# Loading and splitting the first x and the first weights in quarters, on two queues

### What does this kernel compute?

```python
def rms_norm(x, gain):
    return x * lax.rsqrt(jnp.mean(x * x, axis=-1, keepdims=True) + EPS) * gain

h = rms_norm(x, norm_in)
proj = jnp.einsum('bsd,de->bse', h, w_in)              # w_in: 1024 x 9216
u_a, v_a, z_a, q_b, k_b, v_b, z_b, gate_a, gate_b = jnp.split(proj, SPLIT_POINTS, axis=-1)
v_a = rms_norm(gelu(v_a), norm_v)
y_a = chunked_spatial_gating(gelu(u_a), v_a, w_s, b_s) * silu(z_a)
# 8 heads of 128; A[t,s] = sigmoid(z_ts) * prod_{s<j<t} (1 - sigmoid(z_tj))
y_b = stick_breaking_attention(heads(q_b), heads(k_b), heads(v_b)) * silu(z_b)
merged = sigmoid(gate_a) * (y_a @ w_o_gmlp) + sigmoid(gate_b) * (y_b @ w_o_sb)
return rms_norm(x + merged @ w_out, norm_final)
```

### What does the change do?

ScalarE issues the core's number, the gains and all loads of the first four weights; SyncE issues x alone, its first piece in two halves. The first two weights lie as a pair in memory, both weights' columns side by side for each k slice, and are loaded and split in four quarters of 256 KB. TensorE waits per k slice of x and per quarter of the pair. GpSimd takes two of the four squares. In the first run the two k jobs alternate by quarters, and the sums of squares come after two v tiles instead of ahead of them. Warm-up matmuls go from nine to five. V weights of pair cores are laid out in pairs everywhere, so a vv matmul reads 256 contiguous columns for each half. `split_x`, `rest_of_x` and their waits count by k slice.

```diff
-WARM_MATMULS = 9
+FIRST_SPLITS = PARTS + 2
+POOL_SQUARES = [1, 2]
+WARM_MATMULS = 5
...
+def squared(eng, s, c):
+    if c in POOL_SQUARES:
+        eng.wait_ge(s.pool_squared, POOL_SQUARES.index(c) + 1)
+    else:
+        eng.wait_ge(s.act_squared, c + 1 - sum(x < c for x in POOL_SQUARES))
+def staged(c):
+    return CHUNK_K * (c + 1) if c < PARTS else PARTS * CHUNK_K + c - PARTS + 1
...
                 if t == 0:
-                    ev += v[1] + v[2] + x[1] + scaled + v[3] + read[0] + read[1] + x[2] + read[2] + read[3]
+                    ev += v[2] + x[1] + scaled + v[3] + read[0] + read[1] + x[2] + read[2] + read[3]
...
-def load_first(sp, first, s, x_parts, w_first, gains):
+def load_first_x(sp, first, s, x_parts):
+    for c, place in enumerate(first.x_raw):
+        if c == 0:
+            sp.dma_start(place[:, 0:CW], x_parts[c][:, 0:CW]).then_inc(s.first_x_loaded, 16)
+            sp.dma_start(place[:, CW:], x_parts[c][:, CW:]).then_inc(s.x_loaded[c], 16)
+        else:
+            sp.dma_start(place, x_parts[c]).then_inc(s.x_loaded[c], 16)
+def load_first_weights(act, first, s, w_first):
 
     def load_weight(w):
-        sp.dma_start(first.weights[w], w_first[w].rearrange("p (k c) -> p k c", k=KT)).then_inc(s.w_loaded[f"raw{w}"], 16)
-    sp.dma_start(first.gains, gains).then_inc(s.gains_loaded, 16)
-    for c, place in enumerate(first.x_raw):
-        sp.dma_start(place, x_parts[c]).then_inc(s.x_loaded[c], 16)
-        if c < 2:
-            load_weight(c)
+        act.dma_start(first.weights[w], w_first[w].rearrange("p (k c) -> p k c", k=KT)).then_inc(s.w_loaded[f"raw{w}"], 16)
+    def load_weight_parts(c):
+        part = w_first[c // 2][:, c % 2 * CW:(c % 2 + 1) * CW].rearrange("p (k c) -> p k c", k=CHUNK_K)
+        act.dma_start(first.weight_parts[c], part).then_inc(s.first_w_loaded[c], 16)
+    for c in range(PARTS):
...
+    def split_parts(c):
+        act.wait_ge(s.first_w_loaded[c], 16)
+        act.activation(first.w_hi_parts[c], first.weight_parts[c], ACT.Copy).then_inc(s.w_hi_done, 1)
     def split_x(c):
-        act.wait_ge(s.x_loaded[c], 16)
         for k in range(CHUNK_K):
-            ins = act.activation(first.x_hi[:, c * CHUNK_K + k], by_tile(first.x_raw[c][:, k * CW:(k + 1) * CW]), ACT.Copy,
-                                 scale=first.gain_in[:, c * CHUNK_K + k:c * CHUNK_K + k + 1])
-        ins.then_inc(s.x_hi_done, 1)
+            if (c, k) == (0, 0):
+                act.wait_ge(s.first_x_loaded, 16)
+            elif c == 0 or k == 0:
+                act.wait_ge(s.x_loaded[c], 16)
+            act.activation(first.x_hi[:, c * CHUNK_K + k], by_tile(first.x_raw[c][:, k * CW:(k + 1) * CW]), ACT.Copy,
+                           scale=first.gain_in[:, c * CHUNK_K + k:c * CHUNK_K + k + 1]).then_inc(s.x_hi_done, 1)
 
     def square(c):
         if c == PARTS - 1:
@@ -758,49 +794,51 @@
         act.activation(place, first.x_raw[c], ACT.Square).then_inc(s.act_squared, 1)
 
     act.wait_ge(s.gains_loaded, 16)
+    split_parts(0)
     split_x(0)
-    split(0)
+    split_parts(1)
     square(0)
     split_x(1)
-    split(1)
-    square(1)
+    split_parts(2)
     split_x(2)
-    square(2)
+    split_parts(3)
     split_x(3)
+    square(3)
...
 def rest_of_first(dve, first, s):
 
     def rest_of_x(c):
-        dve.wait_ge(s.x_hi_done, c + 1)
         for k in range(CHUNK_K):
             at = c * CHUNK_K + k
-            ins = dve.scalar_tensor_tensor(first.x_lo[:, at], by_tile(first.x_raw[c][:, k * CW:(k + 1) * CW]),
-                                           first.gain_in[:, at:at + 1], first.x_hi[:, at].bitcast(F32), ALU.mult, ALU.subtract)
-        ins.then_inc(s.x_lo_done, 1)
+            dve.wait_ge(s.x_hi_done, at + 1)
+            dve.scalar_tensor_tensor(first.x_lo[:, at], by_tile(first.x_raw[c][:, k * CW:(k + 1) * CW]), first.gain_in[:, at:at + 1],
+                                     first.x_hi[:, at].bitcast(F32), ALU.mult, ALU.subtract).then_inc(s.x_lo_done, 1)
+    def rest_of_parts(c):
+        dve.wait_ge(s.w_hi_done, c + 1)
+        dve.tensor_tensor(first.w_lo_parts[c], first.weight_parts[c], first.w_hi_parts[c].bitcast(F32), ALU.subtract).then_inc(s.w_lo_first, 1)
 
     def rest_of_weight(w):
-        dve.wait_ge(s.w_hi_done, w + 1)
+        dve.wait_ge(s.w_hi_done, PARTS + w - 1)
         dve.tensor_tensor(first.w_lo[w], first.weights[w], first.w_hi[w].bitcast(F32), ALU.subtract).then_inc(s.w_lo_first, 1)
 
     def add_square(c):
-        dve.wait_ge(s.act_squared, c + 1)
+        squared(dve, s, c)
         if c > 1:
             dve.wait_ge(s.squares_added, c - 1)
+        else:
+            squared(dve, s, 0)
         dve.tensor_tensor(first.sum, first.sum, first.squares[(c - 1) % 2], ALU.add).then_inc(s.squares_added, 1)
 
-    rest_of_x(0)
-    rest_of_weight(0)
-    rest_of_x(1)
-    rest_of_weight(1)
+    for c in range(PARTS):
+        rest_of_parts(c)
+        rest_of_x(c)
     add_square(1)
-    rest_of_x(2)
+    rest_of_weight(2)
     add_square(2)
-    rest_of_x(3)
-    rest_of_weight(2)
     rest_of_weight(3)
     add_square(3)
...
+def square_first(pool, first, s):
+    for c in POOL_SQUARES:
+        pool.wait_ge(s.x_loaded[c], 16)
+        pool.tensor_tensor(first.squares[(c - 1) % 2], first.x_raw[c], first.x_raw[c], ALU.mult).then_inc(s.pool_squared, 1)
...
@@ -1413,23 +1457,32 @@
         if part == 0:
             if plan.bank_before[j] is not None:
                 bank_free(plan.bank_before[j])
+            if kind == "vv":
+                weight_ready(j, w - 1)
+            elif w > 1:
+                weight_ready(j, w)
+        if kind == "vv" and part == PARTS // 2:
             weight_ready(j, w)
-        if kind == "k" and i == 0:
-            pe.wait_ge(s.x_lo_done, plan.runs.index(run) * PARTS + part + 1)
+        if w < 2 and run == plan.runs[0]:
+            pe.wait_ge(s.w_lo_first, part + 1)
+        if kind == "k" and i == 0 and run != plan.runs[0]:
+            pe.wait_ge(s.x_lo_done, staged(plan.runs.index(run) * PARTS + part))
         per = KT // PARTS
         for k in range(part * per, (part + 1) * per):
             start, stop = k == 0, k == KT - 1
+            if kind == "k" and i == 0 and run == plan.runs[0]:
+                pe.wait_ge(s.x_lo_done, k + 1)
             if kind == "vv":
-                pair = slice(plan.slot_of[w] - 1, plan.slot_of[w] + 1)
+                both = m.ring_pairs[:, :, plan.slot_of[w] // 2, k]
                 x_hi, x_lo = (x[:, k, run[0]] for x in (m.x_hi, m.x_lo))
-                halves = m.job_bank[j].rearrange("p (h s c) -> p h s c", h=2, s=2)
+                halves = m.job_bank[j].rearrange("p (h c) -> p h c", h=2)
                 if stop:
-                    pe.matmul(halves[:, 0], x_lo, m.ring_hi[:, pair, k], start=False, stop=False)
-                ins = pe.matmul(halves, x_hi, m.ring_both[:, :, pair, k], start=start, stop=stop)
+                    pe.matmul(halves[:, 0], x_lo, both[:, 1], start=False, stop=False)
+                ins = pe.matmul(halves, x_hi, both, start=start, stop=stop)
                 if not stop:
-                    pe.matmul(halves[:, 0], x_lo, m.ring_hi[:, pair, k], start=False, stop=False)
+                    pe.matmul(halves[:, 0], x_lo, both[:, 1], start=False, stop=False)
             elif split:
-                w_hi, w_lo = (x[plan.slot_of[w]][:, k] for x in (m.w_hi, m.w_lo))
+                w_hi, w_lo = (x[w if w < 2 else plan.slot_of[w]][:, k] for x in ((m.pair_hi, m.pair_lo) if w < 2 else (m.w_hi, m.w_lo)))
...
         @block.sync
         def _(sp):
-            sp.dma_start(core_sb[0:1, 0:1], core_id).then_inc(s.core_loaded, 16)
-            load_first(sp, first, s, x_parts, w_first, gains)
+            load_first_x(sp, first, s, x_parts)
             choose(sp, "sp", own_core(sp), lambda plan, m: sync_program(sp, plan, m, s, first, x_parts, x_rows, w_all, gain_row, w_s, b_s, out))
 
         @block.gpsimd
         def _(pool):
             pool.memset(warm[:, :], 0.0).then_inc(s.warm_set, 1)
             set_consts(pool, first, s)
+            square_first(pool, first, s)
             choose(pool, "pool", own_core(pool), lambda plan, m: gpsimd_program(pool, plan, m, s))
 
         @block.scalar
         def _(act):
+            act.dma_start(core_sb[0:1, 0:1], core_id).then_inc(s.core_loaded, 16)
+            act.dma_start(first.gains, gains).then_inc(s.gains_loaded, 16)
+            load_first_weights(act, first, s, w_first)
...
+    def pairs(w):
+        n = len(w) // 2
+        return w.reshape(n, 2, P, KT, P).transpose(0, 2, 3, 1, 4).reshape(n, P, 2, KT * P).transpose(0, 2, 1, 3).reshape(2 * n, P, KT * P)
+    w_paired = w_all.copy()
+    w_paired[V:V + HEADS] = pairs(w_all[V:V + HEADS])
+    w_of = [w_paired if Plan(core).pair else w_all for core in range(CORES)]
```

More of the change, by code:

```diff
@@ L222, in x_phase @@
             order = [(p, j) for p in range(PARTS) for j in jobs]
-            if t == 0:
-                order[1], order[2] = order[2], order[1]
```

(93 more changed lines are left out.)

### What does the profiler show before the change?

One profiled execution on the slowest core, in us unless ns is written; L12 is line 12 of the kernel. 1 busy time (PEld: TensorE's weight loads), 2 busy tenths in 40 slices (PEclk: granted clock), 3 DMA queues, 4 the chain that ended last, 5 costly groups with the idle time before them and its releaser, 6 DMA issues.

```text
span 635.9 us, 8797 instructions; the slowest of 8 cores (595.4 to 635.9 us)
## 1 busy us (share of the span) xinstructions
PE 623.2 (98%) x3556; PEld 535.0 (84%) x3556; DVE 278.0 (44%) x433; ACT 225.8 (36%) x354; POOL 147.7 (23%) x140
## 2 busy tenths in 40 slices
PE   8899999999999999999999999999999999999995
PEld 4788897797988888888888788899899998888884
DVE  3767243634222313232231433247438576536662
ACT  6546224313122202132210322236565366543432
POOL 0000007524230211440030501010018994000000
PEclk9999999999999999999999999999999999999998
DMA  8640013001200101110012020076554555566631
GB/s 243 230 131 1 0 68 133 0 27 42 67 0 2 67 1 66 33 35 1 17 51 67 0 68 1 1 256 224 186 190 146 174 185 196 197 189 218 222 99 66
DMA packets 18514, 62.00 MB, mean 98 GB/s; under 512 B 2082, under 2 KB 3106, under 8 KB 18466
## 3 DMA queue, kind: packets, MB, share of 16 engines
q1 hardware_dynamic: 18178, 60.84, 29.3%
q10 hardware_dynamic: 288, 0.52, 0.2%
HBM read 60.31 MB, written 1.05 MB: 96 GB/s over the span
## 4 chain that ended last, share of the span: by engine, by line
PE 94%; DMA 2%; issue 1%; ACT 1%; DVE 1%; POOL 1%; SPq 0%; POOLq 0%; ACTq 0%
PE bank L1428 16%; PE bank L1435 13%; PE bank L1437 13%; PE bank L1436 13%; PE bank L1430 7%; PE bank L1391 5%; PE bank L1393 5%; PE bank L1392 5%; PE bank L1501 4%; PE bank L1476 4%; PE bank L1484 2%; DMA first_x_raw<-x_parts 1%; PE bank L1357 1%; PE bank L1359 1%; PE bank L1358 1%
## 5 line engine op out<-in xcount | busy, mean ns | idle before, releaser
L1428 PE MATMUL bank<-first_w_r,first_x_r 128*128 128x512 f32 x448 | 160.6, 408 | 0.0
L1435 PE MATMUL bank<-first_x_r,first_w_r 128*128 128x256 f32 (+1 forms) x416 | 147.3, 354 | 2.2 <-POOL first_w_r L1027 1.1
L1437 PE MATMUL bank<-first_x_r,first_w_r 128*128 128x256 f32 (+1 forms) x416 | 138.6, 333 | 1.6 <-issue 1.6
L1436 PE MATMUL bank<-first_x_r,first_w_r 128*128 128x256 f32 (+1 forms) x416 | 138.4, 333 | 0.0
L1430 PE MATMUL bank<-first_w_r,first_x_r 128*128 128x256 f32 x392 | 109.9, 280 | 0.0
L1428 PEld LDWEIGHTS bank<-first_w_r,first_x_r 128*128 128x128 f32 x448 | 81.1, 188 | 16.8 <-issue 2.1
L1435 PEld LDWEIGHTS bank<-first_x_r,first_w_r 128*128 128x128 f32 x416 | 79.0, 190 | 14.0 <-issue 5.2
L1436 PEld LDWEIGHTS bank<-first_x_r,first_w_r 128*128 128x128 f32 x416 | 79.0, 190 | 10.4 <-issue 3.6
L1437 PEld LDWEIGHTS bank<-first_x_r,first_w_r 128*128 128x128 f32 x416 | 78.9, 190 | 9.9 <-issue 2.0
L926 ACT ACTIVATE core_a<-bank 128x512 f32<-128x512 f32 (+2 forms) x40 | 19.7, 491 | 171.9 <-PE bank L1476 171.9
L1430 PEld LDWEIGHTS bank<-first_w_r,first_x_r 128*128 128x128 f32 x392 | 74.1, 189 | 4.3 <-issue 2.2
(11 more groups left out here) (164 smaller groups left out, 952.9 us busy)
## 6 DMA issues: line engine op xcount, KB each, us to landing
first_raw<-w_all SPq DMA_DIRECT2D x56, 512.0 KB, 3.8
core_raw<-w_all SPq DMA_DIRECT2D x36, 512.0 KB, 3.9
core_x_raw<-x_parts SPq DMA_DIRECT2D x8, 512.0 KB, 8.2
first_x_raw<-x_parts SPq DMA_DIRECT2D x4, 512.0 KB, 9.2
first_raw<-w_first SPq DMA_DIRECT2D x4, 512.0 KB, 10.4
core_x_raw<-x_parts SPq DMA_DIRECT2D x4, 256.0 KB, 3.6
core_u<-x_rows SPq DMA_DIRECT2D x2, 512.0 KB, 5.3
core_w_s<-w_s SPq DMA_DIRECT2D x1, 512.0 KB, 7.2
```

Of the source, the lines that this page charges most:

```text
L1428: ins = pe.matmul(halves, x_hi, m.ring_both[:, :, pair, k], start=start, stop=stop)
L1435: pe.matmul(place, w_hi, hi, start=start, stop=False)
L1436: pe.matmul(place, w_hi, lo, start=False, stop=False)
L1437: ins = pe.matmul(place, w_lo, hi, start=False, stop=stop)
```

### How fast was the old version?

| what | value |
|---|---|
| time, median of 3 runs | 637.95 us (637.48 to 642.33) |
| profiled execution, its own time | 637.68 us |
| span of core 2 (slowest) | 635.9 us |
| spans of cores 7, 0, 4, 3 | 631.7, 629.4, 615.9, 614.8 us |
| spans of cores 6, 1, 5 | 603.5, 602.3, 595.4 us |
| PE busy, core 2 | 623.2 us, 98% |
| DVE, ACT, POOL busy, core 2 | 278.0, 225.8, 147.7 us |
| granted TensorE clock, core 2 | 0.997 of full speed |

### Faster or slower?

The kernel needs nearly the same time, 0.47% more.

The changed kernel is slower: its time is 1.0047 of before (95% interval 1.0025 to 1.0069), about 641 us against 637.95. Its profiled execution took 639.88 us (before 637.68). In five of its seven executions a die had a lower granted clock (median of all seven: 651.98 us); they are left out of the ratio.

A forecast was written before the change was run, and what follows sets the result against it. TensorE, busy 98% of the span, was taken as the bound, so only the head's gain counts: k jobs 5.4 us earlier, less about 0.9 us, net 4.5 us from 637.95 us, giving 633.4 us, range 631.0 to 636.3 us.

The forecast's parts named there:

- What the head (all that comes ahead of the second run's sums of squares) gives or takes reaches the end: Whole span: TensorE, busy 98% with almost no idle time after the head, passes the head's gain to the end; nothing else can.
- TensorE starts near 8.5 us: Head: ScalarE ready near 6.4 us, then splits of 0.55 and 0.66 and VectorE's 0.7; first real matmul 3.0 us earlier.
- An earlier start ends the k jobs (the first 48 real matmuls) as much earlier (5.4 us): First run: four quarters of 2.75 us with about 0.4 us of waiting end near 19.9 us, instead of near 25.3.
- return of this stall: Head, TensorE: a stall like the 1.61 us one without a releaser may return; part of the 0.9 us taken off.
- Late sums cost little: First run: sums two tiles later leave the root barely ahead of its use; shares about 0.9 us with weight races and stall.
- the sum: Whole kernel: k jobs 5.4 us earlier, about 0.9 us taken off, net gain 4.5 us from 637.95 us.
- The strongest way to the other side: Head: ScalarE's transfers delay TensorE to 11 us, late third weight and sums stall 3 us: 640 us; no separate chance given.

### Why was the prediction wrong?

The forecast was 4.5 us faster, 633.4 us; measured were 0.47% slower, about 641 us.

- **What the head (all that comes ahead of the second run's sums of squares) gives or takes reaches the end: right on the slowest core, core 2, not on all.** In nine kernels, whose second sums start between 48.86 and 55.87 us on core 2, the rest of its span is 586.7 to 587.4 us. On core 0 the second sums came 6.3 us later than before and the span grew by 0.1 us.
- **TensorE starts near 8.5 us: wrong, it was 12.56 (before 11.53).** I took a quarter weight and half an x piece to land first. ScalarE's eight issues took 5.0 us, which made it ready at 7.34 us instead of 6.4, and the first quarter landed only at 10.31 us, behind 1 MB of x. The second queue brought no bandwidth: 192 GB/s in the first 10 us against 200 before, 330 against 316 in the next 10. From 9 to 12 us the two queues moved about the same number of packets, 194 of x and 199 of weights, but 0.72 MB against 0.37, as a weight quarter has 2 KB per partition and a later x piece 4 KB. The Trainium skill, "DMA: Bandwidth & Descriptors", section "Queues, rings and completion order", says that SyncE and ScalarE each own a row of rings on the same 16 engines, which serve the rows in turn by packets; the trace agrees with its near equal counts. With x held back the quarter landed by 8.02 us, on one queue by 7.31; with two queues alone on the kernel before (on another chip), the first weight landed at 13.40 us on that core instead of 8.49. The 12 KB of gains stood ahead of the quarter on ScalarE's queue, and that queue moved 0.02 MB from 3 to 6 us; how much of the delay is theirs was not tried. Nor is an early landing enough: on one queue the operands were ready near 9.3 us and TensorE started at 11.22, for a reason that stays open.
- **An earlier start ends the k jobs (the first 48 real matmuls) as much earlier (5.4 us): wrong.** On core 2, and on none of the other seven, TensorE stands at one place of its program until about 18 us, with nothing shown that it waits for. Before it stood to 18.17 us after 17 real matmuls; changed, to 18.41 after 14, which left 34 that end near 26.2 us, 0.9 us later than before. On one queue it started 1.34 us earlier and stood to 17.85, again after 14: 0.56 us of the 1.34 were left. With the sums after one tile too, it started 1.71 us earlier and stood to 17.44: 0.97 us were left. By these two pairs 4.06 us of earlier start would have given an estimated 1.7 to 2.3 us over the changed kernel; such a start was not reached in any run. With seven warm-ups TensorE stood after 10 and with nine after 6, to 19.3 and 19.67 us. A warm-up shows as two matmuls and two weight loads, a real matmul as one of each, so two more warm-ups took the place of four real ones: in the kernels of the changed form the stop is at a count of instructions (24 matmul records; in the kernel before, another program, 35). I had called a return of this stall a small risk. That the next block of TensorE's instructions arrives late, behind 4 MB of data, fits these counts, but no run took it away, and the instruction packets in the transfer view do not bear it out: they come at such times on cores without a stop too. It is argued, not shown.
- **Late sums cost little (I took off 0.9 us for this and other things): under-sized.** They cost 1.44 us of TensorE's time, the largest single part of the 2.2 us by which core 2 got longer. The changed program puts them behind two v tiles, and VectorE then does two x pieces before it frees the bank. They could not simply stand first again: the squares are added by 29.1 us instead of 23.9, since VectorE takes all rests first and ScalarE's last square, and with it the third and fourth weight, waits for VectorE's first addition (20.49 us). With the sums after one tile on one queue the wait was gone, the second sums came at 49.55 us instead of 50.87, 0.9 us of it by the sums, and the core took 636.7 us instead of 637.8.
- **The clock and GpSimd were not in the sum.** Behind the pause of 4.36 us the clock was at its lower level, 1.2 GHz: eight matmuls came 0.43 us apart instead of 0.23, 1.7 us in all, and the mean grant from 10 to 20 us was 0.83 against 1.00 before. Part of this only shortened the stop, which was 0.83 us instead of 1.61. While GpSimd squared, one rest of a weight quarter took VectorE 1.63 us instead of 0.69 on core 2, and on one queue the rests of one x piece took 4.03 us, 1.41 once all squares were on ScalarE. The Trainium skill, "SBUF — State Buffer", section "SBUF: two separate sides", has VectorE with two SBUF inputs and a GpSimd operation that reads SBUF exclude one another for a whole instruction; the trace agrees, as that 1.63 us rest ended at 15.37 us, 0.55 us after GpSimd's square.

The main cause of the measured outcome, 2.2 us more on core 2: the late sums added a wait of 1.44 us, and the k jobs ended 0.9 us later, as TensorE started 1.03 us later (the first weight quarter landed at 10.31 us) and ran eight matmuls at the lower clock, while the stop near 18 us and a pause got shorter. The gain did not come because TensorE started at 12.56 us instead of 8.5; the stop would have taken part of an earlier start, as it did with 0.78 of 1.34 us. The strongest way to the other side that I named, late transfers and late sums, 640 us, is close to what happened.

### What carries over to other kernels?

Before you pull a start forward, follow the same engine to its next idle stretch: if one has no releaser and ends at about the same time whatever comes ahead of it, part of an earlier start ends there, and filler work ahead of it can push real work behind it. A second queue is no second bandwidth, and a transfer cut into shorter rows got a smaller share beside longer ones. First operands in one queue in order of use landed earlier here, which alone made nothing faster. When squares or other side work go later, see which buffer their reader frees last.

### What did the runs show of the hardware that was not expected?

- TensorE's stop on core 2 is at a count of instructions: 14, 10 and 6 real matmuls with five, seven and nine warm-ups, to 17.4 to 19.7 us. The other seven cores have none. One instruction packet in the transfer view of the changed kernel, 17 to 18 us, took 5.7% of the 16 engines' time in that microsecond:

```profile
q1 hardware_dynamic: 66, 0.26, 74.1%
q10 hardware_dynamic: 18, 0.06, 17.1%
q14 instruction: 1, 0.01, 5.7%
```

  Such a packet does not settle the cause: core 3, without a stop, shows one between 18.0 and 18.5 us, and with seven warm-ups and all squares on ScalarE the last one ahead of TensorE's return at 19.28 us came between 17.0 and 17.5.

- Two queues side by side moved packets by turns and not bytes: 194 and 199 packets, 0.72 and 0.37 MB, from 9 to 12 us of the changed kernel.
- A transfer of 12 KB (the gains) that is issued beside the large ones held ScalarE until 7.31 us on one queue, though it was issued at 1.39; alone at the head of its queue it took 1.8 us before the change.
- On the chip with the lower grant, the kernel before with its first weight at 13.40 us on core 2 (8.49 us on the first chip, without the second queue) took the same time as without that (664.16 and 664.49 us). Whether the clock gave it back was not tried.
